# The attention's units between the pieces of the recurrence's input product

### Which function is being tuned?

```python
proj = rms_norm(x) @ w_in
q, k, v, pr, g_att, g_rwkv = split(proj)      # 768, 768, 768, 1792, 1024, 1024 columns
q, k = rms_norm(q per head), rms_norm(k per head)
# prompt: 3 groups (window, dilation) = (128,1), (512,4), (2048,16), 4 heads of 64 each
scores = einsum(q_block, [previous k block, current k block]) * 64**-0.5, masked to a band of 129
o = softmax(scores) @ v_blocks                # and its log denominator, for the merge of groups
# sample: 8 tokens, each against 128 picked rows of its cache and its own k, v
o_att = sum over groups of softmax(log denominators) * o
o_rwkv = rwkv7(pr)                            # token by token in the reference, in tiles of 128 here
x = x + (sigmoid(g_att) * (o_att @ w_attn_out) + sigmoid(g_rwkv) * (o_rwkv @ w_rwkv_out)) @ w_o
x = x + (silu(conv3(u)[gate]) * conv3(u)[val]) @ w_down,  u = rms_norm(x) @ w_up
```

### What was edited?

The 24 units move into the recurrence's input product: TensorE does piece 0 and the scores of unit 0, and then for each unit a piece, the scores of the next unit, the transposes, for 17 of the 24 units another piece, and the product with v. ScalarE and VectorE follow the same order. The loops over units and weight blocks are written out. Scores are taken straight from q and k: a product uses the 64 rows of its head, even heads go to bank 2 and odd ones to bank 3; `qz` and GpSimd's copies are gone. Group 2 takes tokens 2i+s, +8, ... with a mask by parity. SP loads q, k and v of each group and the sample tokens' rows, between weight blocks. The sample attention runs on half caches (64 and 65 rows) that come one after another through one buffer, in steps after units 4, 5, 8, 9, 12, 13, 17 and 18; its caches' rows are stored after unit 6, its output after unit 20. The old place of the attention keeps only the loads for the merge and one load of the recurrence's output, which is split right there. In the down product the low parts load in another order, the last one is written in place, and the high passes of the first 8 blocks come ahead of their low passes.

```diff
+DN_ORDER = tuple(range(6, KF - 1)) + tuple(range(6)) + (KF - 1,)
+HLO_PARTS = ((6, 8), (8, 12), (12, KF - 1), (0, 6))
...
-    put("cur2", np.where((j <= i) & (i // HD == j // HD), 0.0, NEG))
+    put("cur2", np.where((j <= i) & (i % 2 == j % 2), 0.0, NEG))
...
+
+            before = 1 + u + (N_TAKE - 1 - N_UNIT) * u // N_UNIT
+            after = 2 + u + (N_TAKE - 1 - N_UNIT) * (u + 1) // N_UNIT
+            return range(before, after)
 
...
+                for n in range(lo, hi):
+                    sp.wait_ge(sem("w_split"), n - 1)
+                    sp.dma_start(wraw[:, n % 2], wst[n]).then_inc(sem(f"w_loaded{n % 2}"), 16)
...
+            def past(kv, half, n):
+
+                if n:
+                    sp.wait_ge(sem("z_past_used"), n)
+                sp.dma_start(szb[:, 0:HD].rearrange("p k j -> p (k j)"),
+                             ins[f"s{kv}c"][:, half * HD * HD:(half + 1) * HD * HD]).then_inc(sem("z_past"), 16)
...
+            weights(2, B_V + 2)
+            past("k", 0, 0)
+            weights(B_V + 2, B_V + 4)
+            for s in range(2):
+                sp.wait_ge(sem(f"stored{s}"), stored_before(B_RW, 0))
+            load_group(0)
+            weights(B_V + 4, B_V + 5)
+            sample_rows(0)
+            weights(B_V + 5, B_V + 6)
+            sample_rows(1)
+            weights(B_RW, B_RW + 1)
+            load_group(1)
+            weights(B_RW + 1, B_RW + 2)
+            sample_rows(2)
+            weights(B_RW + 2, B_RW + 5)
+            past("k", 1, 1)
+            weights(B_RW + 5, B_RW + 7)
+            load_group(2)
+            past("v", 0, 2)
+            weights(B_RW + 7, B_RW + 10)
+            past("v", 1, 3)
+            weights(B_RW + 10, B_RO)
...
+            rw_take(0)
+            exps(0)
+            for u in range(N_UNIT):
+                first, *second = rw_pieces(u)
+                rw_take(first)
+                turned_current(u)
+                if u + 1 < N_UNIT:
+                    exps(u + 1)
+                for p in second:
+                    rw_take(p)
+                store_unit(u)
+                if u == 6:
+                    store_sample_rows()
+                if u == 10:
+                    act.wait_ge(sem("z_max"), 1)
+                    nc.scalar.activation(ssc[:], ssc[:], ACT.Exp, bias=snm[:, 0:1], accum_out=snm[:, 1:2])\
+                        .then_inc(sem("z_exp"), 1)
+                if u == 20:
+                    store_sample_output()
+            for s in range(2):
+                act.wait_ge(sem(f"ao_stored{s}"), 192)
+            act.wait_ge(sem("mm_att"), N_UNIT)
             act.wait_ge(sem("z_rows_stored"), 16 * 6)
...
+            act.dma_start(ym[:, 0:4], orwT).then_inc(sem("or_loaded"), 16)
             act.dma_start(mo9[:, 0], ao[:, S:T].rearrange("g p c -> p g c")).then_inc(sem("mo9_loaded"), 16)
...
             peeled(act, KF, up_pair)
+            act.wait_ge(sem("hlo_stored"), 16 * (KF - 1))
+            act.wait_ge(sem("mm_piece"), P_DN)
+            for n in range(3):
+                load_low(n)
             high_part(KF - 1)
-            store_low_part(KF - 1)
-            act.wait_ge(sem("hlo_stored"), 16 * KF)
-            act.wait_ge(sem("mm_piece"), P_DN)
+            act.wait_ge(sem("h_lo"), KF)
             for s in range(2):
                 act.wait_ge(sem(f"row_stored{s}"), 16 * KF)
-            for n, (a, b) in enumerate(HLO_PARTS):
-                act.dma_start(hlo[:, a:b].bitcast(F32), hloT[a:b].rearrange("c p t -> p c t"))\
-                    .then_inc(sem(f"hlo_loaded{n}"), 16)
+            load_low(3)
...
+            def mask_scores(u):
+
+                g, i, s = of_unit(u)
+                prev = has_previous(g, i, s)
+                dve.wait_ge(sem("mm_score"), u + 1)
+                if u >= 2:
+                    dve.wait_ge(sem("mm_pt"), u - 1)
+                for e in range(2):
+                    src = bank[2 + e][:].rearrange("p (a b t) -> p a b t", a=2, b=2)
+                    if prev:
...
+                                                       ALU.mult, ALU.add).then_inc(sem("a_masked"), 1)
+                dve.wait_ge(sem("a_masked"), 2 * u + 2)
+                dve.wait_ge(sem(f"ao_stored{s}"), 16 * (u // 2))
+                half = slice(0, 2) if prev else slice(1, 2)
+                nc.vector.tensor_reduce(ob[:, s, 256:260], sc[:, s, :, half], AX.XY, ALU.max, negate=True)\
+                    .then_inc(sem("a_max"), 1)
+
+            def turned_previous(u):
+
+                if has_previous(*of_unit(u)):
...
+            def sample_step(u):
+
+                lo, hi, every = szb[:, 0:HD], szb[:, 0:HD], szb[:, 0:HD + 1]
+                wide_q = lambda n: sq[:].unsqueeze(1).broadcast_to([96, n, HD])
+                if u == 4:
+                    dve.wait_ge(sem("z_loaded"), 16 * 17 * G)
+                    link(nc.vector.tensor_scalar(sq[:], sq[:], HD ** -0.5, None, ALU.mult))
+                    dve.wait_ge(sem("z_past"), 16)
+                    link(TT_(lo, lo, wide_q(HD), ALU.mult))
+                elif u == 5:
+                    nc.vector.tensor_reduce(ssc[:, 0:HD], lo, AX.X, ALU.add).then_inc(sem("z_past_used"), 1)
+                    dve.wait_ge(sem("z_past_used"), 1)
+                elif u == 8:
+                    dve.wait_ge(sem("z_past"), 32)
+                    link(nc.vector.tensor_copy(szb[:, HD], snk[:]))
...
+                    nc.vector.tensor_reduce(sso[:, 0], lo.rearrange("p k j -> p j k"), AX.X, ALU.add)\
+                        .then_inc(sem("z_past_used"), 1)
+                elif u == 17:
+                    dve.wait_ge(sem("z_past"), 64)
+                    link(nc.vector.tensor_copy(szb[:, HD], snv[:]))
+                    link(TT_(every, every, ssc[:, HD:2 * HD + 1].unsqueeze(2).broadcast_to([96, HD + 1, HD]), ALU.mult))
+                elif u == 18:
+                    link(nc.vector.tensor_reduce(sso[:, 1], every.rearrange("p k j -> p j k"), AX.X, ALU.add))
+                    dve.wait_ge(sem("z_past_used"), 3)
+                    TT_(sso[:, 0], sso[:, 0], sso[:, 1], ALU.add).then_inc(sem("z_out"), 1)
+
+            dve.wait_ge(sem("v_stored"), 32 * G)
+            mask_scores(0)
+            for u in range(N_UNIT):
+                if u + 1 < N_UNIT:
+                    mask_scores(u + 1)
+                turned_previous(u)
+                take_output(u)
+                sample_step(u)
 
...
+            dve.wait_ge(sem("z_rows_stored"), 16 * 6)
+            dve.wait_ge(sem("z_stored"), 16 * 9)
             nc.vector.memset(st[:], 0.0).then_inc(sem("s_zero"), 1)
...
+            def last_low_part():
+                dve.wait_ge(sem("h_hi"), KF)
+                dve.wait_ge(sem("mm_piece"), P_DN)
+                TT_(hlo[:, KF - 1], cc[:, 1], hhi[:, KF - 1].bitcast(F32), ALU.subtract).then_inc(sem("h_lo"), 1)
...
+            def rw_piece(p):
+
+                c, n = p // 3, p % 3
+                if n == 0:
+                    pe.wait_ge(sem("w_split"), B_RW + c + 1)
+                pe.wait_ge(sem(f"bank_free{p % 2}"), 3 * B_RW // 2 + p // 2)
+                rows_piece(c % 2, n, bank[p % 2])
...
+            def scores(u):
+
+                g, i, s = of_unit(u)
+                if u % 8 == 0:
+                    pe.wait_ge(sem(f"kv_loaded{g}"), (48, 64, 48)[g])
+                pe.wait_ge(sem("a_masked"), 2 * u)
+                for back in (1, 0) if has_previous(g, i, s) else (0,):
+                    for h in range(H):
+                        q, c = f[h % 2], h // 2
+                        a = (2 * c + 1 - back) * P
+                        last = pe.matmul(bank[2 + h % 2][:, a:a + P], tokens(qgs[g % 2][q, c], g, i, s, 0),
+                                         tokens(kgs[g % 2][q, c], g, i, s, back), start=True, stop=True)
+                last.then_inc(sem("mm_score"), 1)
...
+            rw_piece(0)
+            for n in range(2):
+                pe.wait_ge(sem(f"bank_free{n}"), 3 * B_RW // 2)
+            scores(0)
+            for u in range(N_UNIT):
+                first, *second = rw_pieces(u)
+                rw_piece(first)
+                if u + 1 < N_UNIT:
+                    scores(u + 1)
+                turn(u)
+                for p in second:
+                    rw_piece(p)
+                attend(u)
...
+            def down(o, n, at, k, passes):
+                for c in range(3):
+                    for a, b in passes:
+                        last = pe.matmul(bank[3 * (o % 2) + c][:, 0:PC], wpart[a][:, n % 2, at % 8],
+                                         hpart[b][:, k, c * PC:(c + 1) * PC],
+                                         start=(at == 0 and (a, b) == (0, 0)),
+                                         stop=(at == KF - 1 and b == 1))
+                return last
...
                         pe.wait_ge(sem("y_ready2"), 3 * (o - 1))
-                    for k in range(8 * j, min(8 * j + 8, KF)):
-                        for m_, (a_, _) in enumerate(HLO_PARTS):
```

(52 more changed lines are left out.)

402 lines of the change are left out of this document (144 added, 258 removed).

### What does the profiler show before the change?

One profiled execution on the slowest core, in us unless ns is written; L12 is line 12 of the kernel. 1 busy time (PEld: TensorE's weight loads), 2 busy tenths in 40 slices (PEclk: granted clock), 3 DMA queues, 4 the chain that ended last, 5 costly groups with the idle time before them and its releaser, 6 DMA issues.

```text
span 2538.7 us, 39805 instructions
## 1 busy us (share of the span) xinstructions
PE 2043.0 (80%) x16182; PEld 1958.6 (77%) x16182; DVE 1158.4 (46%) x1385; ACT 510.0 (20%) x992; POOL 593.6 (23%) x336
## 2 busy tenths in 40 slices
PE   0999979688888888268237776795999999968998
PEld 0999979677777777257236676794999999968998
DVE  6564023066656776125333335626665666630000
ACT  3232101033322223021222331202212122110000
POOL 1222223322212221020001111231233333313332
PEclk9999989889999999678556568997999999989999
DMA  3622422211110112510132112330222212243221
GB/s 126 160 72 75 92 68 93 89 33 53 53 31 24 53 53 107 216 47 23 44 138 84 47 60 92 118 132 31 75 70 72 67 67 75 71 183 116 87 86 58
DMA packets 108114, 205.79 MB, mean 81 GB/s; under 512 B 34896, under 2 KB 71936, under 8 KB 107264
## 3 DMA queue, kind: packets, MB, share of 16 engines
q10 hardware_dynamic: 85472, 111.21, 13.6%
q1 hardware_dynamic: 22544, 93.09, 11.1%
HBM read 151.72 MB, written 71.37 MB: 88 GB/s over the span
## 4 chain that ended last, share of the span: by engine, by line
PE 69%; DVE 12%; issue 8%; DMA 5%; ACT 3%; ACTq 2%; POOL 1%; SPq 0%; DVEq 0%; POOLq 0%
PE bank L1543 39%; PE bank L1912 9%; PE bank L1591 3%; PE bank L1844 2%; PE bank L1829 2%; PE bank L1694 2%; PE bank L1699 1%; PE bank L1864 1%; DMA hlo<-hloT 1%; PE bank L1627 1%; DVE ydev L1125 1%; PE bank L1837 1%; PE bank L1686 1%; DVE tt L1189 1%; PE bank L1561 1%
## 5 line engine op out<-in xcount | busy, mean ns | idle before, releaser
L1543 PE MATMUL bank<-ahi,whi 128*128 128x344 f32 x2256 | 744.7, 330 | 73.8 <-DVE alo L1471 24.3
L1543 PE MATMUL bank<-ahi,wlo 128*128 128x344 f32 x2256 | 726.3, 322 | 0.0
L1543 PE MATMUL bank<-alo,whi 128*128 128x344 f32 x2256 | 726.2, 322 | 0.0
L417 POOL TENSOR_SCALAR whi<-wraw 128x1024 fp32r<-128x1024 f32 x130 | 143.4, 1103 | 1569.0 <-PE bank L1543 1184.6
L1543 PEld LDWEIGHTS bank<-ahi,whi 128*128 128x128 f32 x2256 | 429.6, 190 | 85.1 <-issue 37.6
L1543 PEld LDWEIGHTS bank<-alo,whi 128*128 128x128 f32 x2256 | 429.0, 190 | 6.9 <-issue 4.4
L1543 PEld LDWEIGHTS bank<-ahi,wlo 128*128 128x128 f32 x2256 | 429.0, 190 | 0.0
L419 POOL TENSOR_TENSOR wlo<-wraw,whi 128x1024 fp32r<-128x1024 f32 x130 | 341.8, 2629 | 10.9
L1912 PE MATMUL bank<-hhi,whi 128*128 128x344 f32 x528 | 172.2, 326 | 27.1 <-DMA hlo<-hloT 27.1
L1912 PE MATMUL bank<-hlo,whi 128*128 128x344 f32 x528 | 171.4, 325 | 0.0
L1912 PE MATMUL bank<-hhi,wlo 128*128 128x344 f32 x528 | 171.4, 325 | 0.0
(11 more groups left out here) (305 smaller groups left out, 2973.3 us busy)
## 6 DMA issues: line engine op xcount, KB each, us to landing
wraw<-in_wst SPq DMA_DIRECT2D x130, 512.0 KB, 3.6
hloT<-hlo_st ACTq DMA_DIRECT2D x22, 516.0 KB, 2.7
gT<-stage ACTq DMA_DIRECT2D x16, 516.0 KB, 2.7
stage<-gT ACTq DMA_DIRECT2D x16, 516.0 KB, 3.3
rwT<-stage ACTq DMA_DIRECT2D x14, 516.0 KB, 2.9
pin<-rwT ACTq DMA_DIRECT2D x8, 903.0 KB, 7.0
out_qkT<-stage ACTq DMA_DIRECT2D x12, 516.0 KB, 2.7
hlo<-hloT ACTq DMA_DIRECT2D x1, 5676.0 KB, 31.8
```

The source lines that it names most:

```text
L417: nc.gpsimd.tensor_scalar(whi[:, s], wraw[:, s], 1.0, 0.0, ALU.mult, ALU.add).then_inc(sem("w_hi"), 1)
L1543: last = pe.matmul(out[:, 0:PC], wpart[a][:, s, k], apart[b][:, k, n * PC:(n + 1) * PC], start=(k == 0 and (a, b) == (0, 0)), stop=(k == K ...
```

### How fast was the old version?

| | us |
|---|---|
| median of 3 runs (2529.2 to 2537.44) | 2534.99 |
| the profiled execution | 2540.83 |
| its span in the trace | 2538.7 |
| TensorE busy in the span | 2043.0 |
| VectorE, ScalarE, GpSimd busy | 1158.4, 510.0, 593.6 |
| mean granted clock of TensorE | 0.897 |

### What did the forecast say?

TensorE was taken to have the work nearly everywhere; 65 - 188.5 - 14.5 = -138 us took the profiled 2540.8 to 2402.8, and the runs' median, 0.23% lower, to 2397 us. Its own range was 2365 to 2425; the whole range ended at 2445.

### Faster or slower?

The edit saved 5.3% of the run time.

| | before | after |
|---|---|---|
| median of 4 runs, us | 2532.09 | 2394.14 (2390.42 to 2402.99) |
| ratio | | 0.947, 95% interval 0.944 to 0.950 |
| profiled execution, span | 2540.83, 2538.7 | 2402.99, 2401.2 |
| TensorE busy, mean granted clock | 2043.0, 0.897 | 1976.0, 0.922 |

The granted clock is a share of the full one. The up projection of before ran at 1.00 from 1748.5 to 2248.6, and the lowest that short stretches show is 0.50, as in the old attention from 1318.3 to 1321.8; between these two a mean of 0.61 is the lower level for some 78% of the time (an estimate from these three).

A forecast was written before the change was run, and what follows sets the result against it.

The forecast's parts named there:

- Part 1: Attention inside the recurrence's input product: the stage becomes 249 us long and ends +65 us later, between +50 and +105.
- the bound of 35: Input product's scores: upper end in us if loading the weights decides at 0.25 each; 18 us was taken at 0.13.
- stalls and switches: Input product: 16 us of TensorE stalls, mostly units without a second piece, and about 5 us for 72 group switches.
- Part 2: Attention's old place, between sample step and gates: first gate product at about 1319.3, -188.5 us, between -194 and -180.
- Part 3: Start of the last product: high parts first, low parts loading earlier, -14.5 us, between 0 and -28.
- The hole stays: Recurrence: the 82 us hole, its last tile's load landing after the cache moves, stays as the change keeps the pace.
- Chain of the units: Rival, input product: VectorE and ScalarE decide, 17 units lose 2.4 us each, +41, 2438 us; chance 0.18.
- Clock: Rival, mixed input product stage: runs at the old attention's 0.61 clock throughout, 149 us more, 2546 us; chance 0.04.
- SP's weights: Rival, input product: weight blocks wait behind SP's queue, +15, 2412 us; chance 0.08.
- signs of being wrong: Mean stage clock under 0.85, waits in units with two pieces, GpSimd waiting for weights, or no 82 us hole.
- Hole closes: Rival, recurrence: the tile's load gets ahead of the cache moves, so the 82 us hole goes, -80, 2317 us; chance 0.04.

The follow-up runs named there:

- e4_moves: Changed kernel with the moves of the old caches cut into 34 and put behind weight blocks of the up projection, not all in the recurrence: 2325.55 us, ratio 0.919.
- e2_runs: Changed kernel with scores of groups 1 and 2 reading 128 neighbouring tokens of q and k, so attending to other tokens than the reference's: ratio 0.943.
- e1_copy_first: Changed kernel with VectorE copying the turned previous block before it masks the next unit's scores: 2387.12 us, ratio 0.944.
- e8_old_down: Changed kernel with the last product's start as before: low parts in the old order and cut, no high parts ahead: 2408.65 us, ratio 0.954.
- e7_one_piece: Changed kernel with one piece in each unit and the other 17 behind the last unit: 2462.99 us, ratio 0.974.

### Why was the prediction right, and where its steps were off?

- **The sum.** Forecast -138 us for the profiled execution, measured 2540.83 - 2402.99 = 137.8. The three parts were off by +9, -4 and -4 us, so that the errors cancel: the closeness is luck, the mechanisms are not. There is more luck in it. From the end of the first stage to the sample phase the two kernels have the same code, and the forecast has no term for it, but the two executions differ there. Behind the hole, the same matmuls took 31.9 us before and 39.5 after, and the stretch that follows, up to the sample phase, 106.6 and 96.2 (before, before, after; the restart of after stands under e4_moves):

```profile
1088.20:1120.10 31.90, 19.93 (x235) 18.09 (x235) 10.80 (x18) 10.80 (x20) 9.96 (x3) 0.76 0.01 5
1120.10:1226.70 106.60, 81.95 (x909) 74.24 (x907) 53.18 (x89) 18.62 (x31) 10.89 (x6) 0.84 0.11 37
```

```profile
1204.50:1300.70 96.20, 71.94 (x909) 65.44 (x907) 52.86 (x89) 18.63 (x31) 11.06 (x6) 0.94 0.12 41
```

- **Part 1, forecast +65, measured +76 at the stage's end, +74 at the sample phase.** The stage took 260 us in place of 249. Scores 33.6 us in place of 18: I priced all of them by a row whose operands lie in runs, and two thirds of the units read every fourth or eighth token. e2_runs takes that away and 11.5 us of score time with it; the other 4 us stay there (22.1 us, 0.16 each where I took 0.13). I had given the bound of 35 for another reason, weight loading; what e2_runs shows is the stride. The products with v took 36.8 in place of 31, a part of the lapses of the clock being in them. The waits were 10 where stalls and switches were put at 21, and the 0.07 us for a switch stands on no row and is shown by no run. The waits do fall in the seven single units, but VectorE's copy of the turned previous block, by which I priced them, exists in three of these alone (3, 6 and 13); there they were 2.26, 2.32 and 1.25, and e1_copy_first shortens them by moving that copy. Units 0 and 10 have no previous block, were put at 2.4 and 2.2 and waited 0.92. What the step lacked is the clock: behind unit 6's wait of 2.32 us the work took (3.42 - 1.94) + (5.5 - 3.8) = 3.2 us more, and some 8 us over the stage.
- **Part 2, forecast -188.5, measured -192.5** (281.3 - 88.8). The order of the chain was right. The load of the recurrence's output took 8.5 us to land where I took 8; the 2 us of latency in that stand on no row, but small stores landed after 1.6 us (5 KB) and 2.2 us (64 KB) in the trace of before. The merge data, put 21.8 us behind the landing of the sample step's store, was there 17.6 us behind it (1386.06), which is about the difference. This is the largest part, and no experiment undid it, so it rests on the two traces alone.
- **Part 3, forecast -14.5, measured -18.7**, of which e8_old_down gives 14.7 back by its trace; of the other 4 some 2 stand in the waits for the loads (27.1 us before, 25.0 in e8_old_down), and where those come from is not shown. The wait for blocks 8 to 11 was 3.85 (forecast 2.6), that for blocks 12 to 20 was 7.71 (10.6). The 3.5 us for the low clock were under 1: without its start of 0.74 and its waits the product took 252.6 us for 1584 matmuls, 0.1595 each where I had 0.159 warm.
- **The hole stays.** Right, some 82 us again, and the reason is shown by e4_moves: the tile's load takes 97.4 us beside the cache moves and 6.7 without them.
- **The rivals.** *Chain of the units*: didn't decide; e7_one_piece shows what it costs without the cover, 67 us, more than the 41 I had worked out, since that left out the clock and single units' longer waits. *Clock*: 0.97 in the stage; it is real but falls for a few us behind single waits, where I treated it as one level for the whole stage. It was 0.75 around the wait of 2.32 us, 0.74 behind one of 0.92, and 1.00 around those of up to 0.9 in e1_copy_first. In the eight traces named under e1_copy_first it fell behind 15 of the 16 waits of 2.3 us, and behind some of the shorter ones. *SP's weights*: TensorE had no wait for a weight block in the stage. Of the signs of being wrong one came, faintly: unit 15, with two pieces, waited 0.49 us. *Hole closes*: no. The upper bounds of the three parts, 105, -180 and 0, add up to 2460 us and not to the 2454 that I gave; nothing hangs on it.

### What carries over to other kernels?

A stage that holds TensorE mostly at its lower clock with chains of small steps (0.61 here) is worth moving between pieces of a dense product (0.97 here); a wait there can cost itself plus the work behind it at the lower level (here 8 us beside 10 us of waits), so count both, and order the other engines so that what TensorE needs next is done first (VectorE's copy, 12 us here). A price read off one row holds for that row's access pattern too (a score took 0.136 us from neighbouring columns, 0.27 to 0.31 with a stride): look at the strides before taking it. When a small load is late for no visible reason, look for bulk moves issued just after it on any queue (here 97.4 us beside them, 6.7 without); spread them over a stage that leaves the queues free (the up projection took 500.2 us with the moves and without). Where a transfer sets the start of a stage, cut all of its DMAs as small as the work waiting for them, the last one too (here 5.7 us of waits in place of 11.6).

### What did the hardware show that was not expected?

- fp32 scores of 64x128 by 128: 0.136 us each from neighbouring columns, 0.27 to 0.31 with every fourth or eighth, and 0.25 to 0.28 when only one of the two operands is strided.
- A load of 903 KB issued 0.39 us before 18,576 KB of moves from DRAM to DRAM on another queue took 97.4 us, where alone it takes 6.7.
- One wait of 2.3 us after dense work was followed by 3.42 us for products that take 1.94 and 5.5 for a piece of 3.8. One of 0.92 in the same trace was followed by a piece of 5.5 too, one of 1.25 by none, and the seven of up to 0.9 in e1_copy_first by none.
- The same 235 matmuls after the same long hole took 39.5 us in one execution, 36.7 in two and 31.7 to 32.3 in seven, with the granted clock between 0.61 and 0.77.
